# Norm of a recurrence tile by tile, overflow counts read behind the last expert, and another order of an expert's last sixteen ranks

## The diff under test

It has three parts. (1) ScalarE and VectorE read the overflow count behind their last expert instead of ahead of the first; GpSimd, SyncE and TensorE read it where they did. (2) The recurrence's norm goes tile by tile: VectorE sums the means at the end of the step after the tile became whole, GpSimd subtracts, ScalarE squares into a buffer of its own and takes the root, VectorE sums and inverts, and GpSimd multiplies, adds and gates at the end of the following step; the last tile's centring and finishing are VectorE's. The accumulator moves from the place of the projection's input to another buffer, each tile has its own semaphore for the transposes, and these go in the order in which tiles become whole. (3) In the row that the router compares ranks with, place 4m + 3 of an expert's 64 has rank 63 - m where it had rank 48 + m; places 4m, 4m + 1 and 4m + 2 keep ranks m, 16 + m and 32 + m.

```diff
@@ -48,6 +48,8 @@
...
 NBLK = NE + MAX_OVER
+
+PLACED = np.stack([np.arange(BLK // 4) + a * (BLK // 4) if a < 3 else BLK - 1 - np.arange(BLK // 4) for a in range(4)], 1).ravel()
 EPS = 1e-6
...
@@ -116,7 +118,7 @@
...
-    row = [e, e * BLK, 8.0 - np.arange(8), np.zeros(1), np.arange(BLK).reshape(4, BLK // 4).T.ravel(), np.arange(NBLK) * BLK, np.zeros(2 * NT), np.zeros(NE), np.zeros(1)]
+    row = [e, e * BLK, 8.0 - np.arange(8), np.zeros(1), PLACED, np.arange(NBLK) * BLK, np.zeros(2 * NT), np.zeros(NE), np.zeros(1)]
...
@@ -1083,7 +1085,8 @@
...
-        yacc = catT[:, 4:8, :].rearrange("p c t -> p (c t)").rearrange("p (t c) -> p t c", t=NT)
+        square4 = hT[:, 4, 0:W]
+        yacc = hT[:, 0:4, :].rearrange("p c t -> p (c t)").rearrange("p (t c) -> p t c", t=NT)
...
@@ -1157,56 +1160,62 @@
 
             rows(0)
             first_x(0)
-            for n in range(STEPS):
+            for n in range(STEPS + 1):
+                early, late = whole(n - 2), whole(n - 3)
+                if early is not None:
+                    centred(nc.gpsimd, pool, early)
                 if n + 1 < STEPS:
                     rows(n + 1)
                     first_x(n + 1)
-
-                if n == N0 + 1:
-                    pool.wait_ge(sem("y_mean"), 1)
-                    centre(nc.gpsimd, y_of(0), nrm4[:, 0:NT_S * NH]).then_inc(sem("y_centred"), 1)
-                    v4, bon = v_of(0)
-                    own.done(nc.gpsimd.tensor_tensor(v4, v4, bon, ALU.mult))
-                if n == N0 + 3:
-                    pool.wait_ge(sem("y_rstd"), 1)
-                    scale_shift(nc.gpsimd, own, 0)
-
-            pool.wait_ge(sem("y_ready"), STEPS)
-            v4, bon = v_of(1)
-            nc.gpsimd.tensor_tensor(v4, v4, bon, ALU.mult).then_inc(sem("v_bonus"), 1)
+                if late is not None:
+                    finished(nc.gpsimd, pool, own, late)
+
+            finished(nc.gpsimd, pool, own, whole(STEPS - 2))
+            with_bonus(nc.gpsimd, whole(STEPS - 1)).then_inc(sem("v_bonus"), 1)
...
-        def tiles_of(g):
...
-        def scale_shift(eng, own, g):
-
-            ts, y4 = tiles_of(g), y_of(g)
-            nt = ts.stop - ts.start
-            own.link(eng.tensor_tensor(y4, y4, nrm_of(g).unsqueeze(2).to_broadcast(list(y4.shape)), ALU.mult))
-            own.link(eng.tensor_tensor(yacc[:, ts], yacc[:, ts], lg_row.unsqueeze(1).to_broadcast([P, nt, W]), ALU.mult))
-            own.link(eng.tensor_tensor(yacc[:, ts], yacc[:, ts], lb_row.unsqueeze(1).to_broadcast([P, nt, W]), ALU.add))
-            own.link(eng.tensor_tensor(yacc[:, ts], yacc[:, ts], rkv[:, 2, ts], ALU.add))
-            eng.tensor_tensor(gate[:, ts], gate[:, ts], yacc[:, ts], ALU.mult).then_inc(sem("rec_tok"), 1)
+        done = [m for m in range(STEPS) if not steps[m][2]]
+
+        def whole(m):
+
+            return done.index(m) if m in done else None
+
+        def tile_of(i):
+            return steps[done[i]][0]
+
+        def nrm_of(i):
+            return nrm4[:, i * NH:(i + 1) * NH]
+
+        def heads(ap):
+            return ap.rearrange("p (h c) -> p h c", c=HD)
+
+        def centred(eng, queue, i):
+
+            y = heads(yacc[:, tile_of(i), :])
+            queue.wait_ge(sem("y_mean"), i + 1)
+            eng.tensor_tensor(y, y, nrm_of(i).unsqueeze(2).to_broadcast([P, NH, HD]), ALU.subtract).then_inc(sem("y_centred"), 1)
+
+        def with_bonus(eng, i):
+
+            t = tile_of(i)
+            v = heads(rkv[:, 2, t, :])
+            return eng.tensor_tensor(v, v, bonus[:, t, :].unsqueeze(2).to_broadcast([P, NH, HD]), ALU.mult)
+
+        def finished(eng, queue, own, i, bonus_done=False):
+
+            t = tile_of(i)
+            y = yacc[:, t, :]
+            if not bonus_done:
+                own.done(with_bonus(eng, i))
+            queue.wait_ge(sem("y_rstd"), i + 1)
+            own.link(eng.tensor_tensor(heads(y), heads(y), nrm_of(i).unsqueeze(2).to_broadcast([P, NH, HD]), ALU.mult))
+            own.link(eng.tensor_tensor(y, y, lg_row, ALU.mult))
+            own.link(eng.tensor_tensor(y, y, lb_row, ALU.add))
+            own.link(eng.tensor_tensor(y, y, rkv[:, 2, t, :], ALU.add))
+            eng.tensor_tensor(gate[:, t, :], gate[:, t, :], y, ALU.mult).then_inc(sem(f"rec_tok{t}"), 1)
 
         def act_phase4(act):
             def growth(k):
...
+
+            def squares(i):
+
+                act.wait_ge(sem("y_centred"), i + 1)
+                if i:
+                    act.wait_ge(sem("y_var"), i)
+                nc.scalar.activation(square4, yacc[:, tile_of(i), :], ACT.Square).then_inc(sem("y_squared"), 1)
+
+            def root(i):
+
+                act.wait_ge(sem("y_var"), i + 1)
+                nc.scalar.activation(nrm_of(i), nrm_of(i), ACT.Sqrt, scale=1.0 / HD, bias=eps[:, 1:2]).then_inc(sem("y_root"), 1)
...
                     residual_out(m)
+                if whole(n - 2) is not None:
+                    squares(whole(n - 2))
...
-                if n == N0 + 2:
-                    for l in range(NT_S):
...
-                if n == N0 + 3:
-                    act.wait_ge(sem("y_var"), NT_S)
-                    nc.scalar.activation(nrm_of(0), nrm_of(0), ACT.Sqrt, scale=1.0 / HD, bias=eps[:, 1:2]).then_inc(sem("y_root"), 1)
...
+                if whole(n - 2) is not None:
+                    root(whole(n - 2))
+
+            squares(whole(STEPS - 1))
+            root(whole(STEPS - 1))
...
-            for t in range(0, NT, 2):
...
+            for i in range(0, NT, 2):
+                act.wait_ge(sem("rec_tr"), i + 1)
+                rec_out(nc.scalar.copy, tile_of(i))
...
+
+            def mean(i):
+
+                dve.wait_ge(sem("y_ready"), done[i] + 1)
+                own.link(nc.vector.reduce_sum(nrm_of(i), heads(yacc[:, tile_of(i), :]), AX))
+                ins = nc.vector.tensor_scalar(nrm_of(i), nrm_of(i), 1.0 / HD, None, ALU.mult).then_inc(sem("y_mean"), 1)
+                if i == NT - 1:
+                    centred(nc.vector, dve, i)
+
+            def variance(i):
+                dve.wait_ge(sem("y_squared"), i + 1)
+                nc.vector.reduce_sum(nrm_of(i), heads(square4), AX).then_inc(sem("y_var"), 1)
+
+            def inverse_root(i):
+                dve.wait_ge(sem("y_root"), i + 1)
+                nc.vector.reciprocal(nrm_of(i), nrm_of(i)).then_inc(sem("y_rstd"), 1)
...
+                if whole(n - 3) is not None:
+                    inverse_root(whole(n - 3))
...
+                if whole(n - 2) is not None:
+                    variance(whole(n - 2))
...
-                if n == N0 + 1:
-                    dve.wait_ge(sem("y_ready"), N0)
-                    for l in range(NT_S):
-                        own.done(nc.vector.reduce_sum(nrm4[:, l * NH:(l + 1) * NH], yacc[:, l].rearrange("p (h c) -> p h c", c=HD), AX))
...
+                if whole(n - 1) is not None:
+                    mean(whole(n - 1))
+            variance(whole(STEPS - 1))
+            inverse_root(whole(STEPS - 2))
+            inverse_root(whole(STEPS - 1))
             dve.wait_ge(sem("v_bonus"), 1)
-            scale_shift(nc.vector, own, 1)
-            for t in range(1, NT, 2):
-                dve.wait_ge(sem("rec_tok"), 2)
-                dve.wait_ge(sem("rec_tr"), t + 1)
-                rec_out(nc.vector.tensor_copy, t)
+            finished(nc.vector, dve, own, whole(STEPS - 1), True)
+            for i in range(1, NT, 2):
+                dve.wait_ge(sem("rec_tr"), i + 1)
+                rec_out(nc.vector.tensor_copy, tile_of(i))
...
@@ -1692,8 +1710,9 @@
...
             pe.wait_ge(sem("y_ready"), STEPS)
-            for t in range(NT):
-                pe.wait_ge(sem("rec_tok"), 1 if t < NT_S else 2)
+            for i in range(NT):
+                t = tile_of(i)
...
@@ -2204,7 +2223,6 @@
...
 
-            count = overflow_count(act)
...
@@ -2213,7 +2231,7 @@
...
 
-            overflow(act, over, count)
+            overflow(act, over, overflow_count(act))
...
@@ -2231,9 +2249,8 @@
...
-            count = overflow_count(dve)
             turns(dve, body)
-            overflow(dve, body, count)
+            overflow(dve, body, overflow_count(dve))
 
```

More of the change, by code:

```diff
@@ L1319, in act_phase4 @@
                     transition_out(k)
-                if n == N0 + 2:
-                    for l in range(NT_S):
-                        act.wait_ge(sem("y_centred"), 1)
-                        nc.scalar.activation(rkv[:, 0, l], yacc[:, l], ACT.Square).then_inc(sem("y_squared"), 1)
-                if n == N0 + 3:
-                    act.wait_ge(sem("y_var"), NT_S)
-                    nc.scalar.activation(nrm_of(0), nrm_of(0), ACT.Sqrt, scale=1.0 / HD, bias=eps[:, 1:2]).then_inc(sem("y_root"), 1)
[L1328 to L1331, removed]
+                if whole(n - 2) is not None:
+                    root(whole(n - 2))
+            squares(whole(STEPS - 1))
+            root(whole(STEPS - 1))
             act.wait_ge(sem("mods_in"), 16 * 7)
@@ L1334, in act_phase4 @@
```

(29 more changed lines are left out.)

## The program it belongs to

```python
def rwkv7_bidirectional(z, mu, w0, w2, a0, a2, g2, k_k, k_a, r_k, lnx_g, lnx_b):
    ...
    wkv = wkv_f + wkv_b                        # 8 heads of 64, both directions
    mean = jnp.mean(wkv, axis=-1, keepdims=True)
    var = jnp.mean(jnp.square(wkv - mean), axis=-1, keepdims=True)
    y = ((wkv - mean) * lax.rsqrt(var + LNX_EPS)).reshape(bsz, seq, RWKV_WIDTH) * lnx_g + lnx_b
    y = y + (bonus_f + bonus_b).reshape(bsz, seq, RWKV_WIDTH)
    return y * g

def hmoe(h, rg_w, rg_b, re_w, re_b, w1, w3, w2):
    ...                                        # two experts per token: tok, eid, wts, sorted by expert
    def block_step(args):
        t, e, wt = args
        xb = hf[t]
        hid = jax.nn.silu(xb @ w1[e]) * (xb @ w3[e])
        return (hid @ w2[e]) * wt[:, None].astype(hf.dtype)
    ...
    out = jnp.zeros_like(hf).at[buf_tok].add(yb.reshape(-1, d))
```

## Where the time went without the edit

| what | value |
|---|---|
| time, median of 3 runs | 1480.28 us (1477.55 to 1485.81) |
| profiled execution, its own time | 1480.52 us |
| its span | 1478.8 us |
| mean granted clock of TensorE | 0.925 |
| TensorE busy | 1174.3 us (79%) |
| VectorE, ScalarE, GpSimd busy | 420.1, 335.8, 273.0 us |
| last step of the recurrence ends | at 755.85 us |
| first matmul of the output projection | at 782.75 us |
| first matmul of the first expert | at 930.71 us |
| share of expert weight loads in the chain that ended last | 24% |

### Profiler output for the unedited kernel

The page is one execution under the profiler, slowest core; times in us unless marked ns, Lnnn a source line. Parts: engine busy times, 40 slices in busy tenths (PEclk is TensorE's granted clock), DMA queues, the critical chain, the costliest instruction groups (busy, mean ns, idle before and its releaser), DMA issues. The chain is left out here.

```text
span 1478.8 us, 29844 instructions
## 1 busy us (share of the span) xinstructions
PE 1174.3 (79%) x13181; PEld 732.4 (50%) x13181; DVE 420.1 (28%) x714; ACT 335.8 (23%) x717; POOL 273.0 (18%) x226
## 2 busy tenths in 40 slices
PE   5999999999957878778738982799878788778760
PEld 3555555554535777767634542455444444444430
DVE  2100234435644444445352334000000000000008
ACT  3200033443323435344411110111010010010004
POOL 0100022222344333334280000111111111111000
PEclk9999999999987999999968995899999999999995
DMA  9893303123323111110057009799999999999965
GB/s 324 302 311 136 114 29 107 50 79 114 118 79 70 46 25 46 25 46 4 3 190 275 29 33 400 266 392 394 395 401 408 405 409 396 402 405 398 402 259 226
DMA packets 77610, 314.73 MB, mean 213 GB/s; under 512 B 9393, under 2 KB 24073, under 8 KB 60735
## 3 DMA queue, kind: packets, MB, share of 16 engines
q1 hardware_dynamic: 71446, 298.94, 54.1%
q0 software_dynamic: 5120, 12.59, 2.4%
q10 hardware_dynamic: 936, 1.61, 0.3%
HBM read 291.56 MB, written 25.74 MB: 215 GB/s over the span
## 5 line engine op out<-in xcount | busy, mean ns | idle before, releaser
L2263 PE MATMUL bank<-arena 128*64 128x256 f32 x2048 | 255.1, 407 | 80.3 <-DMA arena<-in_exp_w 59.0
L1480 PE MATMUL bank<-arena 64*64 64x64 f32 (+3 forms) x7344 | 215.4, 222 | 75.7 <-DVE arena L1382 17.2
L894 PE MATMUL bank<-arena 128*128 128x512 f32 (+1 forms) x736 | 256.3, 496 | 4.1 <-DVE arena L485 2.0
L2263 PEld LDWEIGHTS bank<-arena 128*64 128x64 f32 x2048 | 158.9, 147 | 186.5 <-DMA arena<-in_exp_w 69.3
L1480 PEld LDWEIGHTS bank<-arena 64*64 64x64 f32 (+2 forms) x7344 | 189.9, 126 | 103.4 <-issue 56.1
L894 PEld LDWEIGHTS bank<-arena 128*128 128x128 f32 x736 | 133.9, 189 | 99.1 <-issue 84.7
L2281 PE MATMUL bank<-arena 128*64 128x512 f32 x512 | 116.9, 598 | 16.7 <-ACT arena L2205 16.7
L2152 POOL DMA_INDIRECT arena<-h_scratch,arena x32 | 30.7, 960 | 422.8 <-PE bank L2250 280.8
L2228 DVE TENSOR_TENSOR arena<-bank,arena 128x256 f32<-128x256 f32 x32 | 13.6, 425 | 319.6 <-PE bank L2263 319.6
L2014 PE MATMUL bank<-arena 128*128 128x512 f32 x192 | 87.3, 610 | 1.9 <-PEq L2390 1.9
L2281 PEld LDWEIGHTS bank<-arena 128*64 128x64 f32 x512 | 34.0, 136 | 77.5 <-issue 54.7
(11 more groups left out here) (251 smaller groups left out, 1237.0 us busy)
## 6 DMA issues: line engine op xcount, KB each, us to landing
arena<-in_exp_w SPq DMA_DIRECT2D x96, 2048.0 KB, 44.6
arena<-in_ada_w SPq DMA_DIRECT2D x12, 2048.0 KB
arena<-in_w_in SPq DMA_DIRECT2D x11, 1024.0 KB, 8.3
direction_scratch<-arena SPq DMA_DIRECT2D x6, 1536.0 KB, 5.5
arena<-direction_scratch SPq DMA_DIRECT2D x24, 384.0 KB, 5.4
arena<-pick_out SPq DMA_DIRECT2D x6, 1024.0 KB, 10.2
arena<-in_x_sample SPq DMA_DIRECT2D x8, 512.0 KB, 5.9
arena<-mod_scratch SPq DMA_DIRECT2D x8, 512.0 KB, 9.8
```

What stands on the lines that cost most here:

```text
L894: return nc.tensor.matmul(bank[i % 3][:, 0:GR[p] * GW], w[:, k, :], hT[:, k, PART[p]], start=(k == 0), stop=(k == KD - 1))
L1480: return nc.tensor.matmul(out, lhsT, r, start=start, stop=True, skip_group_check=True)
L2263: ins = nc.tensor.matmul(bank[b + 2 * c.s][BLK * n:BLK * n + BLK, 0:HALF], xT[c.s][:, j, :], slot[c.w][:, j, n * HALF:(n + 1) * HALF], sta ...
```

## A guess before measuring

The prediction took weight loads to bound the experts' stage, with late first loads on the path. Its terms were -9 - 1 - 3 - 2 = -15 us, giving 1465 us, range 1456 to 1475.

## On the chip

Faster: a run takes 1.0% less time than it did.

| what | before | after |
|---|---|---|
| time, median | 1480.72 us (4 runs, 1477.55 to 1485.81) | 1466.2 us (4 runs, 1464.03 to 1468.25) |
| profiled execution, its own time | 1480.52 us | 1468.25 us |
| its span | 1478.8 us | 1466.3 us |
| mean granted clock of TensorE | 0.925 | 0.930 |

The ratio is 0.9899 with a 95% interval of 0.9867 to 0.993: 14.5 us or 1.0% faster by the medians, 12.5 us by the two profiled spans.

The account below looks back on a forecast made before the run.

Parts of the forecast that it names:

- The counts: Start of the experts' stage: first copy follows the transposes, first weight refill goes out 9.2 us earlier, all kept: -9 us.
- the reads at the end: Behind the last expert: the two added count reads fall into the wait for the last rows' way through memory: 0.
- The recurrence: Recurrence steps with the norm tile by tile: a TensorE wait goes, smaller stalls come in, net -1 us.
- a wait of 5.05 us: Recurrence: TensorE's wait for GpSimd's product in the norm of four tiles at once, 5.05 us, goes.
- 4 us of stalls: Recurrence: norm work spread over five iterations stalls an estimated 1 us in each of four, +4 us.
- ScalarE's table loads: Recurrence, in the case against the gain (1481 us; within 0.5% 0.11): table changes cost 2 us more in each of five iterations.
- Behind the last step: Between recurrence and projection: one-tile chain ends earlier, output weights land last, near 778.5, against first matmul at 782.75: about -3 us.
- The order of ranks: Experts' rows: dealing the last quarter backwards evens out DMA engines if these take neighbouring places: -2 us allowed.

## Afterwards

### Why the prediction was right in its sum, and which steps missed

The kernel was forecast at 1465 us with a range of 1456 to 1475, and measured 1466.2 us. The main cause of the gain is the count of overflow blocks, read behind the last expert by ScalarE and VectorE: with that change alone the kernel was 9.5 us faster (ratio 0.9936, 0.9916 to 0.9956). The norm taken tile by tile brought the rest: alone 6.8 us (0.9954, 0.9933 to 0.9976). Together the two ratios make 0.9890, where the whole change measured 0.9899 (0.9867 to 0.993).

**The counts: forecast -9, right in mechanism, about 1 us too large.** The step was that ScalarE's first copy waits for the count, that the copy therefore comes 9.2 us behind its input, and that the refill of the first weight slot, issued after it, leaves the DMA engines idle in a stage whose length their bytes set. In the kernel before, the chain of waits shows what the count cost:

```profile
914.46 14.21 DMA overflow_list<-arena
928.70 0.81 ACTq L2099
```

A store of 24 pairs of numbers had to land first, and took 14.21 us behind megabytes of weights issued ahead of it. With the read moved, the refill came 18.33 us behind the first gather of rows instead of 26.40, which is 8.1 us sooner and not 9.2: the gathered rows reached TensorE 0.4 us later, and from the first expert's first matmul to the refill it took 6.81 us instead of 6.10, at TensorE's half clock for longer (the first 64 matmuls took 10.08 us instead of 9.36). Nearly all of the 8.1 arrived: from that gather to the end the program took 560.50 us instead of 568.39, 7.9 us less. With the counts moved alone it was 561.14, 7.3 us less, inside the interval of the 9.5 that the times give (6.5 to 12.4 by the ratio). The gap of the DMA engines bounds this gain: they had idled for about 10 us (from about 927 to 936.81, an estimate from their share), and in the new kernel they are full until about 922.5 (an estimate from their share too), with the refill at 924.13. In a run in which the clock rose to its full level earlier the first 64 matmuls took 8.64 us and the refill came another 2.2 us sooner, while the engines were still full, and the last wait for weights ended only 0.9 us earlier, counted from the gather. That the reads at the end cost nothing was right: from the last wait for weights to the end 55.0 us stand against 54.9.

**The recurrence: forecast -1, the direction right and both of its terms mis-sized.** The forecast was that a wait of 5.05 us for GpSimd's centring of four tiles goes, and that 4 us of stalls come in. The wait does go: it stands in the two kernels with the old norm and in none of the four with the new one. But it was worth more than its length. In the kernel before, TensorE's granted clock stood at 0.50 (1.2 GHz) for 6 us behind the wait, which is in the eleventh of the twelve steps, and the eight matmuls that ended it took 2.35 us where eight of the same take 1.09 at 1.00 (2.4 GHz). That step went from 31.18 us to 24.1 to 24.2 in three kernels with the new norm, 7.0 us, and to 25.79 in the profiled execution of the new kernel, which had a stretch at lower clock there. The stalls are smaller than forecast: TensorE waits 2.5 us in all for the next chunk's rows, which now stand behind GpSimd's six products of a tile. The three steps ahead of that one took 75.18 us instead of 70.92, and the 4.3 looks like the forecast 4, but about 1.6 of it is again the clock; at full clock they take 2.7 us more. So these four steps together gave 1.1 us in the profiled execution of the new kernel and 2.7 to 3.0 in the three others with this norm.

From the recurrence's first transition (ScalarE's 16-bit copy of it in the first step) to the outcome of its last step the profiled execution shows -3.2 us. TensorE's idle time there fell from 63.1 to 61.2 us (59.5 to 60.2 in the three others), and its busy time, for the same matmuls, from 235.0 to 233.8, which is clock. Between the four kernels with the new norm the busy time varies from 231.6 to 236.5 us, so one pair of executions can't confirm a forecast of 1 us. The largest piece of clock is at the end: the 96 matmuls ahead of the last outcome took 4.54 us before, at a granted clock of 0.50, and 2.84 us after, at 1.00, and 2.51 us of the stretch hang on it. With the norm alone changed they took 4.59 us, so the norm tile by tile doesn't by itself keep the clock up there. Three of the four kernels with the new norm ended the recurrence at full clock, neither of the two with the old one; why stays open.

ScalarE's table loads cost little: in the steps in which tiles are finished TensorE's waits for ScalarE are 3.4 us before and 3.8 after. The page "ScalarE: Activation LUTs" of the Trainium skill, in "What ACT_TABLE_LOAD costs", gives about 1283 ns for a table load plus about 1380 ns of drain at each change of set. The load agrees, at 1.28 us in the trace. The drain doesn't show: in the new kernel

```profile
649.67 0.58 ACT L1257 CAST arena<-bank 128x512 f16<-128x512 f32 x1 [3.52 <-PE bank L1498]
650.28 1.28 ACT L1296 ACT_TABLE_LOAD   x1
...
651.57 0.30 ACT L1296 ACTIVATE arena<-arena 128x8 f32<-128x8 f32 x1
```

the load starts as the copy ahead of it ends, and the root starts 1.29 us behind the start of its load. The measurement decides: 1.3 us for a change in this place.

**Behind the last step: forecast -3, measured -2.7, right, and for the reason given.** The chain of the norm became 9.5 us shorter (the last copy of the transposed result out of TensorE's bank ended at 781.69, 25.8 us behind the last step's outcome; now it ends at 770.7, 16.3 us behind), but only 2.7 us of it arrive, since the modulation rows and 4 MB of output weights are requested at the last outcome and fill the DMA engines until 776. With one more megabyte loaded behind them the stretch from the last outcome to the projection took 27.44 us, where three kernels with the new norm and without that load took 24.20, 24.90 and 25.19, although no engine computes anything more.

**The order of ranks: forecast -2, missed: nothing shows it.** With the old order put back into the new kernel the ratio to the kernel before was 0.9905 (0.9873 to 0.9938) beside 0.9899 (0.9867 to 0.993), so the two orders can't be told apart. The times alone don't exclude 2 us, but from the gather to the end the two kernels with the old order took 559.47 and 561.14 us and two with the new one 560.50 and 559.28. The 2 us were allowed on the condition that rows are dealt to DMA engines by neighbouring places, and they need one engine with more rows than the others to end the stream. No trace here shows single engines, so which half of this fails stays open. In the profiled executions the recurrence gave 2.2 us more than forecast and so stands in for the missing 2: the sum came out close partly by luck.

The profiled spans differ by 12.5 us and the medians by 14.5. The program reached its recurrence 1.72 us later in the profiled execution of the new kernel (459.42 against 457.70), in a part that the change doesn't touch; with the counts alone it was 458.56, so that is spread between executions.

### What to carry to other kernels

A value that decides only what happens at the end (a count, a flag) should be read where it is used: a read ahead of the main loop makes the loop wait for a small store, and here that store, issued behind large loads from the same queue, took 14.21 us. In a stage bounded by loads, look for the stretch in which the DMA engines are idle: moving the next request earlier gains at most that gap. A wait in front of matmuls can cost more than its length: here 5.05 us of waiting were followed by 6 us at half clock, and the step without them was 7.0 us shorter in three of four kernels. And before a chain of arithmetic is shortened in front of a barrier, find out when the loads that share the barrier land: here 9.5 us of shorter chain brought 2.7.

### What the runs showed of the hardware that was not expected

A store issued right behind weight loads on the same queue took 14.21 us to land. TensorE's granted clock was at half (1.2 GHz) for 6 us behind a wait of 5.05 us in the eleventh of the recurrence's twelve steps, in both kernels that had the wait. At the start of the expert stage it stood at half after the router's sparse matmuls (1.2 us of matmuls in 890 to 900 of the new kernel), and it came to full (2.4 GHz) some microseconds into the first expert's dense ones: the first 64 matmuls took from 8.56 to 10.08 us in six kernels with the same ones to do, according to when it rose. The clock also fell to half in the last, sparse step of the recurrence in three of six kernels, which made 96 matmuls take 4.4 to 4.6 us instead of 2.84. Splitting GpSimd's products over tiles made them a little dearer: centring four tiles in one instruction took 3.61 us before, 0.90 a tile, and centring one takes 1.04 us.
